# Decayed queries earlier, TensorE's layers written out, the norms' order, and one half's high parts by Pool

### What is the reference?

```python
def encoder_layer(x, pos, mem_k, mem_v, a_past, rec, lw):
    g, b = lw['ln_g'], lw['ln_b']
    x = layer_norm(ALPHA * x + 0.5 * swiglu(x, lw['ffn1_gate'], lw['ffn1_up'], lw['ffn1_down']), g[0], b[0])
    mix, state = parallel_mixer(x, pos, a_past, rec[0], rec[1], rec[2], rec[3], rec[4], rec[5], lw)
    x = layer_norm(ALPHA * x + mix, g[1], b[1])
    x = layer_norm(ALPHA * x + cross_attention(x, mem_k, mem_v, lw['x_wq'], lw['x_wo']), g[2], b[2])
    x = layer_norm(ALPHA * x + 0.5 * swiglu(x, lw['ffn2_gate'], lw['ffn2_up'], lw['ffn2_down']), g[3], b[3])
    return x, state

def parallel_mixer(...):      # four head groups from one projection of x
    ...
    ya = band_attention_prompt(qa, ka, va, lw['a_rel_bias'])          # A: softmax attention
    ret_new, ob = chunk_scan(retention_chunk, ret_s, (qb_, kb_, vb))  # B: retention
    ...

def retention_chunk(S0, xs):
    ...
    o = jnp.einsum('bhlm,bmhe->blhe', scores, v)
    o = o + jnp.einsum('blhd,bhde->blhe', q, S0) * q_dec[None, :, :, None]   # the decayed queries
    S = jnp.exp(L * log_g)[None, :, None, None] * S0 + jnp.einsum('blhd,blhe->bhde', k * k_dec, v)
    return S, o
```

### Which lines change?

- TensorE's loop over the layers is written out as two bodies. In the second, the statistics of half 1 of the layer before (`stats_above`) come between the fourth and fifth k steps of the first two units of FFN 1.
- The heads of the mixer and of FFN 2 take, for half 0, the banks of A and B first and the four rotating banks behind them; they wait until half 0 of the norm is scaled.
- VectorE makes the decayed queries of group B (`qw`) in steps 8 and 9 of attention A, not behind the third round of output products. A spacer in on-chip memory moves `qw` off the tile of probabilities.
- In the norms behind an FFN, ScalarE squares the mean before it loads its next table, and VectorE's low part of the last hidden half comes one scaling later.
- In norm 1, the high parts of half 1 are made by Pool, not by ScalarE.
- Pool splits the memory three units of weights later.

```diff
-            with pe.Fori(0, DEPTH) as l:
+            for l in range(DEPTH):
                 owed = 2
...
                     for h in range(2):
                         labels = [(*n, h) for n in names]
                         banks = ROT + [A.bank[h], B.bank[h]]
-                        between = (lambda: stats(before, 1)) if h == 0 and before is not None else None
+                        if h == 0 and before in (0, 2):
+                            banks = banks[4:] + banks[:4]
+                            pe.wait_ge(ln_scaled.sem, ln_scaled.value(l, 8 * before + 4))
+                        between = None
+                        if h == 0 and before is not None:
+                            between = lambda: stats(before, 1)
+                        elif h == 0 and l:
+                            between = lambda: stats_above()
                         two_as_ready(u, x_stage, banks, labels, h, between)
...
+                def stats_above():
+
+                    n = stats_done.n
+                    stats(3, 1, ("ffn", 1), l - 1)
+                    stats_done.n = n
...
-                stats(3, 1, ("ffn", 1))
+                if l == DEPTH - 1:
+                    stats(3, 1, ("ffn", 1))
...
+                    if (j, h) == (1, 1):
+                        return
                     act.wait_ge(y_done.sem, y_done.value(l, KT * (2 * j + h) + 2 * g + 2))
                     b = slice(2 * g, 2 * g + 2)
                     inc(f(x_hi[:, b, half(h)], y[:, b, half(h)], ACT.Copy), x_hi_done)
...
                     silu_half(fi, FT - 1, 1)
+                    mean_square(j, 0)
                     nc.scalar.preload_act_table_set("natural_log_exp_and_others")
-                    mean_square(j, 0)
                     rstd(j, 0)
...
                     scale(j, 0, 0)
-                    hidden_half(fi, FT - 1, 1)
+                    hidden_made(fi, FT - 1, 1)
                     scale(j, 0, 1)
+                    hidden_half_lo(FT - 1, 1)
...
+                    if n in A_DECAY:
+                        p = A_DECAY.index(n)
+                        step(v.tensor_tensor(qw[:, p, 0:TP].rearrange("p (t n) -> p t n", t=4),
+                                             pc[:, 2 + p, 0:TP].rearrange("p (t n) -> p t n", t=4),
+                                             qdec[:, p:p + 1, :].to_broadcast([P, 4, P]), ALU.mult))
+                        step(v.tensor_tensor(qw[:, p, TP:TOK], pc[:, 2 + p, TP:TOK], qdec[:, p, 0:TS], ALU.mult))
...
                 add_down(("mix", 2), range(2, 4))
-                for p in range(2):
-                    step(v.tensor_tensor(qw[:, p, 0:TP].rearrange("p (t n) -> p t n", t=4),
-                                         pc[:, 2 + p, 0:TP].rearrange("p (t n) -> p t n", t=4),
-                                         qdec[:, p:p + 1, :].to_broadcast([P, 4, P]), ALU.mult))
-                    step(v.tensor_tensor(qw[:, p, TP:TOK], pc[:, 2 + p, TP:TOK], qdec[:, p, 0:TS], ALU.mult))
                 for p in range(2):
                     states("b", p, HD, lambda t: gl[:, p, 0:1], gl[:, p, 1:2])
...
-                units(mix + HEAD, cross - 5)
+                units(mix + HEAD, cross - 2)
                 split_mem()
-                units(cross - 5, cross + 2)
+                units(cross - 2, cross + 2)
                 squares_sum(1, 0)
                 squares_sum(1, 1, ("mix", 3))
+                for g in range(4):
+                    b, c = slice(2 * g, 2 * g + 2), slice(HT, TOK)
+                    pool.wait_ge(y_done.sem, y_done.value(l, KT * 3 + 2 * g + 2))
+                    pool.tensor_scalar(x_hi[:, b, c], y[:, b, c], 1.0, 0.0, ALU.mult, ALU.add).then_inc(x_hi_pool, 1)
```

More of the change, by code:

```diff
@@ L124 @@
 A_STEPS = [(p, *x) for p in range(2) for x in [("t", t) for t in range(4)] + [("s", 0), ("s", 1)]]
-A_ROWS, A_PROJ, A_ROT, A_TURN = (2, 5), (1, 3, 7, 9, 11), (4, 6, 10, 12), (1, 2, 4, 5)
+A_ROWS, A_PROJ, A_ROT, A_TURN, A_DECAY = (2, 5), (1, 3, 7, 9, 11), (4, 6, 10, 12), (1, 2, 4, 5), (8, 9)
 COUNTS = {
@@ L133 @@
     "pairD0.1_free": 23, "pairD1_full": 119, "pairD1_free": 119, "pairD1.0_full": 23, "pairD1.0_free": 23,
-    "pairD1.1_full": 23, "pairD1.1_free": 23, "x_hi_done": 32, "x_ready": 32, "h_hi_done": 62, "h_ready": 62,
+    "pairD1.1_full": 23, "pairD1.1_free": 23, "x_hi_done": 28, "x_ready": 32, "h_hi_done": 62, "h_ready": 62,
     "sq_done": 64, "s2_added": 48, "y_added": 12, "var_done": 8, "rstd_done": 8, "ln_scaled": 32, "dve_step": 266,
@@ L283, in build_program @@
             cs = sb("cs", [P, 2, 6, P], scope=s)
+            beside_pr = sb("beside_pr", [P, 256], scope=s)
             qw = sb("qw", [P, 2, TOK], scope=s)
@@ L370, in build_program @@
         x_ready = counted("x_ready", KT)
+        x_hi_pool = sem("x_hi_pool")
         h_hi_done = counted("h_hi_done")
@@ L449, in _ @@
             pe.sem_inc(unit_done, UNITS - 2)
-            with pe.Fori(0, DEPTH) as l:
+            for l in range(DEPTH):
                 owed = 2
+                if l:
+                    for c in sem_list:
+                        c.n = 0
+                    for pair in (A, B, D0, D1):
+                        for b in (pair, *pair.bank):
+                            b.n = 0
                 def take(pair, label, at=0, index=None):
@@ L463, in fill, with read_done @@
                     ins.then_inc(pair.full.sem, 1)
-                def read_done(label):
+                def read_done(label, layer=None):
                     pair, n = uses[label]
-                    pe.wait_ge(pair.free.sem, pair.free.value(l, n + 1))
+                    pe.wait_ge(pair.free.sem, pair.free.value(l if layer is None else layer, n + 1))
                 def pairs_read(*pairs):
@@ L748, in ffn, with stats @@
                     tail(u0 + FFN_UNITS - TAIL, fi, j, h0, ("ffn", fi))
-                def stats(j, h, label=None):
+                def stats_above():
+                    n = stats_done.n
+                    stats(3, 1, ("ffn", 1), l - 1)
+                    stats_done.n = n
+                def stats(j, h, label=None, layer=None):
+                    layer = l if layer is None else layer
                     c = slice(h * HT, h * HT + HT)
@@ L760, in stats @@
                         for n in range(KT):
-                            read_done((label, h, n))
+                            read_done((label, h, n), layer)
                             i = mm(b.t[:, 0:HT], avg, y[:, n, c], start=(n == 0), stop=(n == KT - 1))
@@ L765, in stats @@
                         await_ev("y_summed", 2 * j + h + 1)
-                    pe.wait_ge(stats_ready.sem, stats_ready.value(l, 2 * j + h + 1))
+                    pe.wait_ge(stats_ready.sem, stats_ready.value(layer, 2 * j + h + 1))
                     for pair, src in ((B, s2),) if label else ((A, s1), (B, s2)):
@@ L2082, in lo @@
                 def lo(j, h, g):
-                    dve.wait_ge(x_hi_done.sem, x_hi_done.value(l, 4 * (2 * j + h) + g + 1))
+                    if (j, h) == (1, 1):
+                        dve.wait_ge(x_hi_pool, 4 * l + g + 1)
+                    else:
+                        dve.wait_ge(x_hi_done.sem, x_hi_done.value(l, 4 * (2 * j + h - (j > 1)) + g + 1))
                     inc(v.tensor_tensor(group(x_lo, h, g), group(y, h, g), group(x_hi, h, g).bitcast(F32),
```

### What did one profiled run look like?

How to read it: one execution, slowest core, us unless ns; L and a number is a source line. 1 busy time by engine, 2 the same in 40 slices (tenths; PEclk the granted TensorE clock), 3 DMA queues, 4 the chain that set the end, 5 groups by cost and what they waited for, 6 DMA issues and landing times.

```text
span 2458.7 us, 50000 instructions
## 1 busy us (share of the span) xinstructions
PE 2344.7 (95%) x17534; PEld 2274.2 (92%) x17534; DVE 1689.4 (69%) x2559; ACT 933.1 (38%) x1774; POOL 1439.8 (59%) x1589
## 2 busy tenths in 40 slices
PE   7999999999888999999999999999999889999997
PEld 7999999998777899999999999999887878999997
DVE  6777776554657877777568777666446668777775
ACT  3333324533336633333343333254233266333324
POOL 4666667644246766556747556767441667666564
PEclk9999999999999999999999999999999999999999
DMA  5222222122212132223212222222131221232221
GB/s 193 92 97 94 86 93 93 62 68 78 85 52 72 53 103 86 89 82 108 81 56 104 86 85 102 94 68 79 59 105 49 74 76 44 87 103 86 93 91 51
DMA packets 62652, 206.54 MB, mean 84 GB/s; under 512 B 7320, under 2 KB 14488, under 8 KB 61848
## 3 DMA queue, kind: packets, MB, share of 16 engines
q1 hardware_dynamic: 52288, 184.83, 22.6%
q10 hardware_dynamic: 10200, 19.59, 2.4%
HBM read 195.73 MB, written 7.88 MB: 83 GB/s over the span
## 4 chain that ended last, share of the span: by engine, by line
PE 84%; DVE 6%; issue 3%; POOL 2%; ACT 2%; ACTq 0%; DVEq 0%; POOLq 0%
PE pairD L506 21%; PE pairB L686 19%; PE pairA L686 14%; PE pairD L515 8%; PE pairA L506 7%; PE pairB L506 4%; PE pairA L515 2%; PE pairB L515 2%; POOL w L2566 1%; POOL scratch L2626 1%; DVE y L2045 1%; PE pairB L1147 1%; DVE y L2073 1%; PE pairB L1001 0%; DVE h_lo L2181 0%
## 5 line engine op out<-in xcount | busy, mean ns | idle before, releaser
L2583 POOL TENSOR_TENSOR w<-w_raw,w 128x256 fp32r<-128x256 f32 x360 | 320.0, 914 | 305.3 <-DVE w_0f L1897 271.5
L2566 POOL TENSOR_TENSOR w<-w_raw,w 128x256 fp32r<-128x256 f32 x556 | 481.0, 896 | 11.6
L2559 POOL TENSOR_SCALAR w<-w_raw 128x1024 fp32r<-128x1024 f32 x139 | 154.7, 1113 | 297.4 <-issue 256.5
L506 PE MATMUL pairD<-h_hi,w 128*128 128x288 f32 x1536 | 280.5, 299 | 18.4 <-DVE cs L2348 7.2
L506 PEld LDWEIGHTS pairD<-h_hi,w 128*128 128x128 f32 x1536 | 231.5, 191 | 21.9 <-DVE cs L2348 7.5
L686 PE MATMUL pairB<-tq,w 128*128 128x288 f32 x1728 | 247.4, 295 | 0.0
L1963 DVE TENSOR_TENSOR y<-y,pairD 128x576 f32<-128x576 f32 x256 | 192.1, 750 | 79.2 <-PE pairD L506 78.3
L686 PEld LDWEIGHTS pairB<-tq,w 128*128 128x128 f32 x1728 | 235.9, 188 | 0.0
L506 PE MATMUL pairD<-h_hi,d 128*128 128x288 f32 x1152 | 205.7, 295 | 1.2 <-DVE y L1963 1.2
L515 PE MATMUL pairD<-x_hi,w 128*128 128x288 f32 x832 | 175.0, 302 | 23.3 <-DVE w L1800 12.4
L2583 POOL TENSOR_TENSOR e<-w_raw,e 128x256 fp32r<-128x256 f32 x72 | 67.3, 956 | 214.9 <-ACT e L1269 214.9
(11 more groups left out here) (439 smaller groups left out, 6254.7 us busy)
## 6 DMA issues: line engine op xcount, KB each, us to landing
w_raw<-in_stream SPq DMA_DIRECT2D x348, 512.0 KB, 3.5
scratch<-pc ACTq DMA_DIRECT2D x32, 72.0 KB, 2.2
out_ak<-pa ACTq DMA_DIRECT2D x2, 1152.0 KB, 4.4
out_y<-y SPq DMA_DIRECT2D x8, 288.0 KB, 2.2
mem_raw<-in_mem ACTq DMA_DIRECT2D x2, 1024.0 KB, 4.8
cst<-in_consts ACTq DMA_DIRECT2D x1, 1804.0 KB, 9.4
tb_dram<-in_rel ACTq DMA_DIRECT2D x2, 768.0 KB
y<-in_x ACTq DMA_DIRECT2D x2, 576.0 KB, 7.1
```

The costliest lines, as they stand in the source:

```text
L506: ins.append(mm(out[0:m, half, 0:n], wt, mv_[:, c:c + n], start=(start and i == 0), stop=(stop and i == 2)))
L2559: pool.tensor_scalar(hi, w_raw[:, j], 1.0, 0.0, ALU.mult, ALU.add).then_inc(unit_hi, 1)
L2566: i_ = pool.tensor_tensor(lo[:, b], w_raw[:, j, b], hi[:, b].bitcast(F32), ALU.subtract)
L2583: i_ = pool.tensor_tensor(lo[:, c], src[:, c], hi[:, c].bitcast(F32), ALU.subtract)
```

### What were the times without the change?

| | |
|---|---|
| median of 3 runs | 2466.77 us (2464.84 to 2467.1) |
| the profiled execution's own time | 2460.5 us |
| its span | 2458.7 us |
| TensorE busy | 2344.7 us (95%) |
| VectorE busy | 1689.4 us (69%) |
| Pool busy | 1439.8 us (59%) |
| ScalarE busy | 933.1 us (38%) |
| chain that ended last | TensorE 84%, VectorE 6%, issue 3%, Pool 2%, ScalarE 2% |
| TensorE's granted clock, mean | 0.989 of full speed |

### What did the forecast say?

TensorE, busy for 95% of the span, was taken as the bound, so only its idle time and slow matmuls after stops could be won. Terms: 9 + 4 + 5 - 2 + 1 = 17 us, so 2450 us, range 2441 to 2460.

### Did it help?

Run time stayed within half a per cent, up by 0.45%.

The change made the kernel slower: 2476.52 us (2472.96 to 2481.26, 7 runs) beside 2466.77 us (2461.44 to 2469.92, 7 runs) for the kernel before, a ratio of 1.0045 with a 95% interval of 1.0030 to 1.0059.

The account below looks back on a forecast made before the run.

Parts of the forecast that it names:

- I subtract 1 us a layer: Second FFN's head: the first pair waits for the last scaling, part hidden by a 1.5 us weight wait; 2 us lost.
- the way to slower: Rotated banks stop both heads 2.5 us a layer, Pool's copies delay cross attention 2 us, state sums still wait: 2474 us; slower 0.05.
- The state sums of group B: TensorE's wait for `cs`: 3.1 us a layer leave the path, half the slow matmuls' loss returns; 9 us over two layers.
- The first norm: Head's 1.9 us wait for a bank: about 2 us a layer saved until the second half's squares hold it; 4 us.
- The layers' border: TensorE's loop turn, 3.2 us, goes and four k steps run before the last statistics; 5 us, VectorE's loop still turning.
- Pool's copies: Copies of x_hi on Pool take ScalarE's place one for one: 0 us.
- The end: The end of the kernel gains 1 us.

### Why was the prediction wrong?

The prediction was faster by 17 us, to 2450 us; measured was slower by 9.8 us. The main cause of the measured outcome is the turned bank order in the head of the second FFN, with the wait for the scaling that comes with it, which costs the changed kernel 22.0 us: with the old order put back there, and all other parts of the change kept, it took 2454.48 us instead of 2476.52. The kernel before with this order alone took 2492.1 us instead of 2466.15.

**The step that failed: "I subtract 1 us a layer" for that head.** In half 0 the turned list takes the two banks of pairs A and B first and the four rotating banks (0 to 3) behind them. The prediction priced the later start of the first pair (until the last scaling) and took a later wait for weights as cover. It did not follow the turned list to the next taker of each bank. Half 1 still begins in rotating banks 0 and 1, and half 0 now puts tile 1 there, not tile 0. VectorE reads tile 1 behind the four low parts of the token sums (5.16 us). In the changed kernel TensorE stood still for 7.71 us before half 1 in layer 0; with VectorE's reading of tile 1 moved ahead of the low parts the wait was 3.13 us and the kernel took 2467.03 us. Beside the kernel with the old order, the stage is 11.2 us longer in layer 0: 2.6 us for the later first pair, 6.65 us more until half 1, and 2.0 us since half 1's matmuls ran in part at the lower clock around the stop (granted 0.70 between 845 and 862 us, 1.00 with the old order).

The profile of the kernel before had the price. There, TensorE (first row) began half 1 before VectorE (the others) read tile 1:

```profile
847.46 0.29 PE L515 MATMUL pairD<-x_hi,w 128*128 128x288 f32 x1
...
845.26 0.44 DVE L1844 SCALAR_TENSOR_TENSOR scratch<-scratch,pairD 128x288 f32<-128x288 f32 x1
...
848.64 5.17 DVE L1877 TENSOR_TENSOR tq<-tq_f,tq 128x1152 fp32r<-128x1152 f32 x4
853.73 0.45 DVE L1844 SCALAR_TENSOR_TENSOR scratch<-scratch,pairD 128x288 f32<-128x288 f32 x1
```

Tile 0's hidden half was made at 845.26, ahead of half 1's start at 847.46; tile 1's at 853.73 to 854.18. To make half 1 wait for the second instead of the first moves its start by an estimated 854.18 - 847.46 = 6.7 us if VectorE keeps its times, and twice that is 13 us, without the clock and the later first pair. The prediction's sentence on the way to slower had stops of 2.5 us in these heads and missed this one.

**The state sums of group B: right, and a little larger than forecast.** Forecast were 4.5 us a layer from making the decayed queries earlier, so that VectorE has `cs`, the operand that the sums wait for, sooner. In layer 0, TensorE came to them 0.7 us later than in the kernel before and left them 4.6 us earlier, 5.3 us in all; in layer 1 the same difference is 5.4 us. The wait for `cs` became 0.60 us, from 3.6. A decayed query takes 0.69 and 0.22 us inside attention A, and behind it VectorE still waits 0.96 us for ScalarE, so it is off the path there, as the changed kernel's timeline shows (VectorE, then TensorE):

```profile
668.50 0.69 DVE L2486 TENSOR_TENSOR qw<-pc,cst 128x512 f32<-128x512 f32 x1
669.22 0.22 DVE L2489 TENSOR_TENSOR qw<-pc,cst 128x64 f32<-128x64 f32 x1
670.40 0.17 DVE L2460 RECIPROCAL small<-small 128x2 f32<-128x2 f32 x1 [0.96 <-ACT pr L1651]
...
711.18 0.50 PE L514 MATMUL pairD<-h_hi,w 128*128 128x288 f32 x2 [0.60 <-DVE cs L2377]
```

The matmuls behind it ran at full clock, where the kernel before had 0.89 in this stretch (busy times and granted clock by stretch, of the changed kernel):

```profile
700.00:730.00 30.00, 27.24 (x261) 24.69 (x259) 17.98 (x37) 7.71 (x13) 17.81 (x23) 1.00 0.22 71
```

**What attention A gave back was not forecast.** TensorE came out of the first norm 2.6 us ahead, and at the end of attention A it was 0.7 us behind. Between 605 and 660 us the granted clock was 0.94, where it had been 1.00 in the kernel before at the same work; with the old bank order in FFN 2 it was 0.94 as well. This is not tied to the change alone. The kernel with VectorE's hidden half moved in FFN 2 does the same as the changed kernel up to that FFN, and its trace has the lower clock in an earlier stretch, between 550 and 605 us; it lost 2.0 us where the changed kernel lost 3.3. Busy times and granted clock by stretch, the changed kernel first, that one behind it:

```profile
550.00:605.00 55.00, 54.65 (x432) 51.81 (x429) 22.38 (x32) 12.64 (x23) 24.18 (x30) 1.00 0.27 87
605.00:660.00 55.00, 47.84 (x335) 41.41 (x334) 34.47 (x65) 18.28 (x42) 18.13 (x22) 0.94 0.27 85
...
550.00:605.00 55.00, 54.65 (x409) 51.73 (x408) 21.21 (x31) 11.90 (x22) 23.63 (x30) 0.94 0.25 78
605.00:660.00 55.00, 47.52 (x352) 40.83 (x351) 35.36 (x66) 19.01 (x43) 19.11 (x24) 1.00 0.29 94
```

The kernel before with the new bank order alone differs from the kernel before only from FFN 2 on, and it had 0.97 between 605 and 660 us. So part of the 5 us that the state sums gain is lost earlier, on stretches at the lower clock whose place differs between executions of the same work; why the clock falls in one place or another stays open.

**The first norm: 2 us a layer forecast, 2.1 us in layer 0 and 0.7 us in layer 1, and the 2.1 us mostly by luck.** The prediction would put the mean's banks first, so that the head no longer waits for a bank that VectorE's addition frees, until the second half's squares hold it. The start of the head did move by 3.6 us in layer 0. But the waits that went (1.94 us and one of 0.63 us) came back as one for Pool's squares, 2.52 us (before, then after):

```profile
414.43 0.37 PE L515 MATMUL pairD<-x_hi,w 128*128 128x288 f32 x1 [1.94 <-DVE y L2045]
...
416.64 0.72 PE L792 MATMUL pairA<-scratch,cst 128*128 128x288 f32 x2 [2.52 <-POOL scratch L2656]
```

What differs in layer 0 is the clock: granted 0.87 between 412 and 425 us before, and 1.00 after. In the trace of the kernel with the old bank order in FFN 2 and norm 1's high parts made by ScalarE again, which has this first norm as the changed kernel has it, the clock was 0.87 there, and the norm gained 0.3 us. The squares that were named as the limit took the whole gain of the wait.

**The layers' border: 5 us forecast, 2.3 us measured.** The head began 10.2 us earlier with the old bank order in FFN 2 kept (1222.63 against 1232.82 us), but it met others that had not moved:

```profile
1222.63 0.37 PE L523 MATMUL pairD<-x_hi,w 128*128 128x288 f32 x1 [0.87 <-DVE y L2070]
...
1247.82 0.37 PE L523 MATMUL pairD<-x_hi,w 128*128 128x288 f32 x1 [1.60 <-DVE scratch L1869]
...
1268.53 0.40 PE L701 MATMUL pairA<-x_hi,e 128*128 128x288 f32 x1 [1.28 <-POOL w L2613]
...
1244.44 1.36 DVE L1890 TENSOR_TENSOR tq_f<-y 128x1152 f32<-128x1152 f32 x1 [3.06 <-issue]
```

VectorE turned its own loop (3.06 us of issue) and freed half 1's bank late, and then the first tile pair waited for Pool. TensorE's three waits in these rows add up to 3.75 us, where the trace of before has 4.35 us of waits at the border; the rest of the 2.3 us goes with the clock, granted 0.88 between 1228 and 1242 us before and 1.00 here. So the wait that was named went, VectorE's loop, named too, took part of it back, and the size was off.

**Pool's copies: 0 forecast, and 0.7 us measured, which the scatter of the runs covers.** With ScalarE making these high parts again, on top of the old bank order, the kernel took 2453.75 us (2452.82 to 2455.51) instead of 2454.48 (2452.94 to 2458.38). They do push a weight unit of Pool beside VectorE's four products with the softmax's reciprocals, which then took 3.16 us instead of 1.14. The Trainium skill, "GPSIMD Engine Reference", section 1 Specifications, says that the engine shares its memory interfaces with VectorE, with contention for VectorE's instructions in a two-port mode or with two inputs from that memory; the two durations agree with that, and no run here shows whether these products, with one tensor as input, ran in such a mode.

**The end: 1 us forecast, nothing measured.** From the first tile pair of the last FFN to the last matmul, the difference to the kernel before stays as it was (15.5 and 15.4 us later; with the old bank order 6.3 and 6.2 us earlier).

Without the step that failed, the prediction's terms add up to 19 us, and with the old bank order the kernel gained 11.7 us in the medians and 6.2 us in the profiled executions (that of the kernel before took 2460.5 us, beside a median of 2466.15). The rest of the difference is, as far as these traces show it, the border, the first norm of layer 1, the end, attention A, and the cross attention, which gave back 3.0 and 1.6 us with the old bank order; the last two had no term in the sum.

### What carries over to other kernels?

When a list of rotating buffers is turned, write down for each buffer who reads it last and who takes it next, for both halves and the passes behind them: the stage that was turned may gain while the next one waits for a reader that was never urgent. The profile of before has the price, as the end of the new reader minus the start of the new taker. A bundle of changes hides this; where most waits shrink and the time grows, follow the start of the same matmul through both traces and look for the one stage where it slips.

### What did the runs show of the hardware?

- A stop of TensorE cost more than itself here: the stretch of the wait of 7.71 us and of the matmuls behind it (845 to 862 us) ran at a granted clock of 0.70, and the half's matmuls took 21.3 us instead of 19.3.
- The granted clock fell in different places in executions that had done the same work: between 605 and 660 us it was 0.94 in the changed kernel and 1.00 with an edit that acts only later, in FFN 2, and between 550 and 605 us it was 1.00 and 0.94. A microsecond or two between two single traces can be no more than that.
- A turn of an engine's loop over the layers goes with idle time: 3.23 us on TensorE before, still 3.3 us with the new bank order alone, and no more than 0.88 us, for VectorE's additions, where the loop is written out; 3.05 to 3.24 us on VectorE, where the loop stayed. The last statistics of the layer changed their place together with TensorE's loop, so the loop alone was not tried.
